# Dealing a tile's eight norm outputs out at once, when its root is there

**Trace summary.** The page is one execution under the profiler, slowest core; times in us unless marked ns, Lnnn a source line. Parts: engine busy times, 40 slices in busy tenths (PEclk is TensorE's granted clock), DMA queues, the critical chain, the costliest instruction groups (busy, mean ns, idle before and its releaser), DMA issues.

```text
span 2640.8 us, 42441 instructions; the slowest of 8 cores (2617.5 to 2640.8 us)
## 1 busy us (share of the span) xinstructions
PE 2383.4 (90%) x15952; PEld 1137.6 (43%) x15952; DVE 1152.4 (44%) x1726; ACT 1003.7 (38%) x1545; POOL 224.1 (8%) x311
## 2 busy tenths in 40 slices
PE   3799898999999777999999998899999987699997
PEld 1344443444445433444444544344444552244443
DVE  1466653323245563323246775432324555432333
ACT  2455763103143463203244676420324345530224
POOL 1111100000000120000001110000000003000000
PEclk9899999999999898999999999899999997899999
DMA  9755604554523104755434341355542320133222
GB/s 184 153 120 126 123 5 95 96 96 96 96 45 77 31 2 77 125 96 96 80 68 117 103 99 21 64 96 96 96 80 48 75 46 0 33 54 59 49 49 96
DMA packets 75447, 209.31 MB, mean 79 GB/s; under 512 B 6768, under 2 KB 17136, under 8 KB 75248
## 3 DMA queue, kind: packets, MB, share of 16 engines
q0 software_dynamic: 46544, 165.76, 35.4%
q1 hardware_dynamic: 28704, 40.83, 4.6%
HBM read 329.59 MB, written 31.46 MB: 137 GB/s over the span
## 4 chain that ended last, share of the span: by engine, by line
PE 78%; ACT 6%; DMA 5%; DVE 5%; issue 5%; SPq 1%; ACTq 0%; DVEq 0%; POOL 0%; POOLq 0%
PE ps L896 56%; PE ps L945 10%; DMA ring<-wall 3%; PE ps L1026 2%; PE ps L978 2%; PE ps L1006 2%; DVE scr L1253 2%; PE ps L919 2%; DVE scr L1296 1%; PE ps L1009 1%; ACT hTs L1119 1%; PE ps L908 1%; DMA xTs<-xT 1%; DVE xTs L1266 1%; SPq L1475 1%
## 5 line engine op out<-in xcount | busy, mean ns | idle before, releaser
L896 PE MATMUL ps<-hTs,ring 128*128 128x512 bf16 x4160 | 942.2, 388 | 86.3 <-ACT hTs L1119 65.2
L896 PE MATMUL ps<-big,ring 128*128 128x512 bf16 x3072 | 683.5, 380 | 8.1 <-DVE scr L1253 5.9
L896 PEld LDWEIGHTS ps<-hTs,ring 128*128 128x128 bf16 x4160 | 411.1, 100 | 599.2 <-issue 136.9
L1128 ACT ACTIVATE big<-ps 128x512 f32<-128x512 f32 x384 | 229.0, 596 | 793.2 <-PE ps L896 788.8
L1266 DVE SCALAR_TENSOR_TENSOR xTs<-ps,mod,xTs 128x512 f32<-128x512 f32 x288 | 234.2, 817 | 572.8 <-PE ps L896 534.6
L1272 DVE TENSOR_TENSOR big<-big 128x512 bf16<-128x512 f32 x384 | 265.9, 692 | 473.0 <-ACT big L1128 473.0
L896 PEld LDWEIGHTS ps<-big,ring 128*128 128x128 bf16 x3072 | 299.8, 98 | 370.1 <-issue 14.6
L1083 ACT ACTIVATE scr<-xTs 128x512 bf16<-128x512 f32 x200 | 122.9, 624 | 355.9 <-DVE xTs L1266 308.1
L1379 POOL DMA_DIRECT2D ring<-wall x140 | 100.2, 716 | 1795.3 <-PE ps L896 1236.2
L1296 DVE SCALAR_TENSOR_TENSOR scr<-ps,vecs_s,scr 128x512 f32<-128x512 f32 (+1 forms) x320 | 194.8, 664 | 39.9 <-PE ps L978 37.8
L945 PE MATMUL ps<-hTs,ring 128*128 128x512 bf16 x768 | 191.7, 392 | 18.2 <-DVE scr L1253 7.4
(11 more groups left out here) (72 smaller groups left out, 1425.9 us busy)
## 6 DMA issues: line engine op xcount, KB each, us to landing
ring<-wall POOLq DMA_DIRECT2D x140, 1024.0 KB, 10.0
kTo<-big SPq DMA_DIRECT2D x48, 256.0 KB, 2.5
vo<-big SPq DMA_DIRECT2D x48, 256.0 KB, 2.4
scr<-tabs POOLq DMA_DIRECT2D x16, 736.0 KB, 7.8
scr<-big SPq DMA_DIRECT2D x128, 54.0 KB, 3.0
yT<-scr SPq DMA_DIRECT2D x24, 256.0 KB, 2.1
xTs<-xT POOLq DMA_DIRECT2D x2, 2048.0 KB, 29.4
xTs<-xT SPq DMA_DIRECT2D x1, 2048.0 KB, 25.6
```

Source lines behind the costliest of these rows:

```text
L896: ins = e.matmul(ps[b], lhsT=wv[:, kc, fc * fw:(fc + 1) * fw], rhs=src[:, kc, t * 512:(t + 1) * 512], start=(kc == 0), stop=(kc == nk - 1))
L1128: e.activation(out=relu_t[u % 3][:, :], in_=ps[b], func=AF.Relu).then_inc(sems["relu"], 1)
```

**Old kernel.**

| what | value |
|---|---|
| time, median of 3 runs | 2646.01 us (2639.67 to 2648.8) |
| the profiled execution: its own time / span of its slowest core | 2642.38 us / 2640.8 us |
| busy: TensorE, VectorE, ScalarE | 90%, 44%, 38% |
| share of the chain that ended last: TensorE, ScalarE, VectorE | 78%, 6%, 5% |
| TensorE waiting for the write of a normed chunk (L1119), start of the MLP of layers 0, 1, 2, 3 | 10.9, 20.8, 11.0, 19.8 us |
| TensorE's granted clock, share of full, 352.2 to 392.8 us / 392.8 to 420.0 us / 979.0 to 1031.0 us | 0.96 / 0.83 / 0.81 |

**Task.**

```python
for l in range(DEPTH):                              # DEPTH 4, d 1024
    h = rms_norm(x, norm_g[l, 0]) * (1 + sc1) + sh1
    y = attention(h) if l % 2 == 0 else conv_module(h)   # each ends in a d x d product
    x = x + g1 * y
    h = rms_norm(x, norm_g[l, 1]) * (1 + sc2) + sh2
    x = x + g2 * (square(relu(h @ w_up[l])) @ w_down[l])  # 1024 -> 4096 -> 1024
y = rms_norm(x, final_g)
# rms_norm(x, g) = x * rsqrt(mean(x * x) + 1e-6) * g
```

**Modification.** The rate at which outputs are dealt becomes 8 in the MLP's up products (from 1), its down products (from 3), attention's first projections and output projection (from 2) and the convolution module's first product (from 2). In its second product (`pw2`) the rate stays 1. The lag from a residual's group to the sum of its square becomes 2 in the output projection (from 3).

```diff
@@ mlp: up
                         p.n["relu_slot", u] = ("hid", l, j, fc, t)
-                        p.tick()
+                        p.tick(8)
@@ mlp: down, last two pieces (tile by tile)
                     residual("down", l, j, fc, t, (j % 4) * 2 + fc, 40, b, ctx, 2)
-                    p.tick(3)
+                    p.tick(8)
@@ attention: output projection, evacuation
-                residual("o", l, fch // 4, fch % 4, t, fch, 16, b, ctx, 3)
+                residual("o", l, fch // 4, fch % 4, t, fch, 16, b, ctx, 2)
@@ attention: first projections
             part(0, 8)
-            p.tick(2)
+            p.tick(8)
```

**Outcome.** Slower: a run takes 0.87% more time than it did.

The changed kernel took 2672.13 us in the median of five runs, the kernel before 2641.88 us in the five runs timed beside it. The ratio is 1.0087 (95% interval 1.0067 to 1.0107): slower by 0.9%, about 23 us. The profiled executions: 2663.85 us after, span 2662.3 us, against 2642.38 and 2640.8 us. The slowest core is core 1 in both, so the two traces are compared core for core.

What follows compares the result with a forecast made beforehand. TensorE was taken to bound the kernel, so only its waits around norms matter: 73 us added, 62 us removed, so 2657 us, 8 in 10 between 2628 and 2682; chances 0.24 faster by over 0.3%, 0.2 within 0.3%, 0.56 slower.

Steps and rivals of the forecast that it cites:

- Won where an MLP starts: At the four MLP starts, norm outputs dealt at once cut TensorE's waits of 65.2 us; some 46 us back.
- Four short waits for the bank: Waits for a norm's bank, 9.3 us, costing some 16 us with slower products behind them, would mostly go.
- a supplement of 10 us: Added at the down products' tile changes for longer waits where the rotation draws the norm's own bank early.
- A square behind eight outputs: Last down products: ScalarE's eight outputs delay the square; 3.3 us wait plus 1.7 slower products, two tile changes, four layers: 40 us.
- Output projection: Two attention layers: square 6.8 us late plus 1.7, twice, 17 us; existing 2.82 us wait becomes some 5.5, twice, 6 us.
- The way to the other side: Squares and banks come in time for the down products, removed waits win: about 2615 us; chance 0.24 of over 0.3% faster.
- the 1.7 us of slower products: At down-product tile changes, about 1.7 us of slower products behind each new 3.3 us wait, 5 us together.

**Why the prediction was right, and where its sizes were off.**

The forecast was 2657 us, slower by some 11 us. Measured were 2672.13 us, 1.0087 of the time before (1.0067 to 1.0107), some 23 us. The direction was right by its mechanism. That the number came near is in part luck, since it is a small difference of large terms: the losses were forecast at 73 us and came to 57 (from root to root on core 1, in the output projections and the last down products), the gains at 62 us and came to 36 (in the MLPs), and the two errors partly cancelled.

The main cause of the slowdown is that a tile's eight norm outputs, dealt at once, stand as one block on the queues of VectorE and ScalarE (5.2 to 5.3 and 5.75 us), and TensorE waits behind that block in two ways. The norm's PSUM bank goes back into the rotation while its eight multiplications are still queued, so that a following group of products draws it: these waits grew from 9.3 to 42.5 us at the MLP's and the convolution module's products. And the next chunk's residual and square stand behind the block, so that their sum is late: these waits grew from 33.2 to 69.3 us. Of the two the early bank is the one whose removal shows by itself: with the bank alone given back five ticks later, all else as changed, the kernel took 2620 to 2628 us in place of 2664 to 2672, 0.9918 of the time before. With the sums alone two groups later it took 2661 to 2669 us, 1.0025. But the bank is not the whole loss: with the bank late, the output projections and the tile changes in the down products still took 45 us more than in the kernel before, out of 60 in the whole change (mean of the eight cores, from root to root). With both, the bank late and the sums later, the kernel took 2581 to 2585 us, 0.9715.

- **Won where an MLP starts: forecast 46 us.** The mechanism was right: the wait for normed chunks fell from 65.2 to 10.2 us. (Eight of its nine waits before lay at the MLP starts; the ninth, 2.7 us, at the first product of a convolution module.) From root to root the MLPs gave back 8.5 us behind attention and 27.3 behind the convolution module, 35.8 in all, because 16.4 us of waits for the norm's bank (3.5 to 5.1 us each, one at each of the four starts) came in. With rate 8 at the up products alone the kernel took 2613 to 2618 us, 0.9884 of the time before.
- **Four short waits for the bank, "mostly go too", 16 us.** This is the step that failed. They did not go; waits of this kind rose to eight and 42.5 us. The prediction counted longer draws of the bank as a supplement of 10 us; in the down products three of them took 20.9 us in all, at the first product of a convolution layer one took 5.3.
- **A square behind eight outputs, about 3.3 us at a tile change in the down products, and 40 us with the slower products behind it.** Right in kind: 2.9 to 3.0 us where the bank was not drawn first. The prediction put the delay down to ScalarE; VectorE, where the residual stands behind the multiplications, holds the square up nearly as long. The 40 us were too much for the squares alone: five of the eight tile changes waited for a square (14.7 us), three for the bank, and together they cost 38.3 us, against 50 with the supplement for the bank. With the bank given back late all eight waited for a square, 23.4 us in all, and cost 21.6 us net on core 1: the slower products followed only half of these waits, and three waits for the bank of 1.98 us that the kernel before had there fell away. Rate 8 in the down products alone cost 1.0152 of the time before, some 40 us.
- **Output projection: waits of 5.5 and 6.8 us in each attention layer, 23 us.** Measured waits 5.0 and 6.0 to 6.4 us; from root to root the projections cost 18.8 us. This projection's edits alone cost 1.0083 of the time before.
- **The way to the other side, squares and banks that come in time.** They did not: at each of the eight tile changes in the down products one of the two waits appeared.

So the direction came from two waits that were worked out from durations: three outputs in 2.23 us give eight in about 6 us, and 5.75 us were measured. What was undersized is the wait for the norm's bank: 16 us won and 10 lost by the forecast, 33.2 us more of it by the trace.

The mechanism rests on ScalarE and VectorE taking their work strictly in order. The trace of the changed kernel shows it: a residual whose products were through at 759.42 begins at 763.89, behind the eight multiplications that VectorE began at 758.77, and its square begins at 765.21, behind the eight outputs that ScalarE began at 759.55. The Trainium skill, on the page "Perfetto Trace Analysis", section "Tensor Engine Instruction (MATMUL, LD_WEIGHTS)", calls these engines "strict FIFO". The trace agrees.

Open stays how much of the late bank's gain the old rates would have had too: the kernel before had 25.7 us of waits for a norm's bank, and no run gave it back late with the old rates. The convolution modules of layers 1 and 3, from the last root of the down products ahead to the second root behind, took 6.7 us more and 3.8 us less on core 1, but over the eight cores the first figure runs from -2.8 to +7.7 and the second from -4.9 to -0.2, so layer 1's is not a finding. How far the slower clock alone counts was not measured by itself either.

**What to carry to other kernels.**

In an in-order queue, deal out a burst of work only as large as the slack of the next consumer behind it: 5.75 us of outputs ahead of a square that is wanted one group of 3.6 us later made waits of 2.9 to 3.0 us at all eight tile changes of the down products (with the bank given back late), and the same burst with the sum two groups later left three of 0.78 us. When work is listed earlier, whatever is given back at the moment of listing (here a bank in a rotation) is given back earlier too, though it comes free no sooner; give it back by the time that the work takes. Where two waits lie in the same place, take both away before judging either: the later sums alone won next to nothing (1.0025 in place of 1.0087), and 0.9715 with the late bank. Rates that fit one stretch need not fit another: here 8 won 30 us in the up products and lost 40 and 22 us in two others.

**What the runs showed of the hardware.**

Waits of about the same length were followed by different speeds. In the kernel with rate 8 and the bank given back late, 16 products took 5.30 us behind a wait of 3.00 us, and 3.61 us behind one of 2.88 us:

```profile
739.41 5.30 PE L906 MATMUL ps<-big,ring 128*128 128x512 bf16 x16
...
758.82 3.61 PE L906 MATMUL ps<-big,ring 128*128 128x512 bf16 x16
```

The granted clock over the two stretches (the view of busy times by stretch, the clock third from the end) tells them apart:

```profile
739.40:744.80 5.40, 5.40 (x19) 2.09 (x18) 0.00 (x0) 0.17 (x1) 0.00 (x0) 0.68 0.01 3
758.80:762.50 3.70, 3.70 (x19) 1.68 (x18) 0.00 (x0) 0.18 (x1) 0.00 (x0) 1.00 0.00 0
```

Of core 1's eight waits of 2.88 to 3.00 us at tile changes, four were followed by 16 products of 5.06 to 5.30 us and four by 3.61 to 3.62. So the 1.7 us of slower products that the forecast put on every wait of this size are paid behind some and not behind others.
